# Three more modulation tiles ahead of the first gathers, the second half's keys behind them, and stages listed in parts, in a two-layer PEER trunk on one core

## The chip, the core and the metric

One core of one Trainium2 chip runs the whole program in one launch. The metric is the device time of one execution in microseconds (us), the median of three runs; beside it one execution was taken by the hardware profiler. Everything is float32.

## What is computed

The reference, cut to what matters here (SEQ is 256, D_MODEL 1024, two layers; layer 0 has attention and pooling as its mixer, layer 1 a gated convolution):

```python
def reference(x, c, ...):
    c_act = jax.nn.silu(c)
    for layer in range(DEPTH):
        mod = c_act @ ada_w[layer] + ada_b[layer]
        sh1, sc1, g1, sh2, sc2, g2 = split(mod, 6)
        h = rms_norm(x, norm_mix_g[layer]) * (1.0 + sc1) + sh1
        if layer % 2 == 0:
            q, k, v, u = split(h @ ab_w_in)
            q = rms_norm(q per head); k = rms_norm(k per head)
            y = concatenate([dilated_sliding_attention(q, k, v), multiscale_pool(u)]) @ ab_w_out
        else:
            y = short_gated_conv(h, conv_w_in, conv_w, conv_w_out)
        x = x + g1 * y
        h = rms_norm(x, norm_ffn_g[layer]) * (1.0 + sc2) + sh2
        x = x + g2 * peer_ffn(h, peer_w_q, peer_key1, peer_key2, peer_u, peer_v)
    return x

def peer_ffn(h, w_q, key1, key2, u_tab, v_tab):   # per chunk of 128 tokens
    q = h @ w_q                                   # 8 heads of 2 x 128
    v1, i1 = top_k(q[first half] @ key1.T, 16);  v2, i2 = top_k(q[second half] @ key2.T, 16)
    vs, ci = top_k(v1[:, None] + v2[None, :], 16)
    expert = e1 * 128 + e2;  g = softmax(vs)
    act = gelu(einsum('td,thkd->thk', h, u_tab[expert]))
    return einsum('thk,thkd->td', g * act, v_tab[expert])
```

## The kernel before, in words

**Work and tiles.** 128 partitions hold 128 tokens, so the 256 tokens are two chunks (c = 0, 1; "the second half" is chunk 1). A visit v is one chunk in one layer: 0 and 1 in layer 0, 2 and 3 in layer 1. Each visit gathers 128 x 128 expert rows of 8 KB (u and v side by side) in 128 gather steps, one step n being one indirect DMA of 1 MB into one of 9 slots of `ring` (`fetch`, L555). For a step VectorE makes the dot products with `hrep` (`gather`, L1337), ScalarE the gelu and the weights (L1099, L1105), and TensorE adds the weighted rows into PSUM (`add_rows`, L903). The fetch of step n waits until TensorE has added step n - 9.

**What sets the order.** `order` (L171 to L187) is one list of stages. Each engine's program goes through that list and emits its own share of each stage, so every engine works strictly in that order. Up to the first `gather` the list is written out by hand ("the front"); after that `lane` (L127) lays stages between gather steps, spread by the costs in `COST` (L61). A stage such as `("query", v, h)` stands for the matmuls on TensorE and, at the same place in the list, for the read of their PSUM bank on ScalarE. `fills` (L202) says which of the 8 PSUM banks a stage fills; the semaphores `full` and `free` of a bank count fills and reads.

**Weights.** SyncE loads every 1 MB weight tile into one of 3 slots of `wring` (`load`, L510), in the order in which the stages use them (`source`, L256), and waits before a load until the tile of three loads before was used (`wait_wring_used`, L484 to L500).

**Modulation.** The 24 tiles `(layer, i)` of `mod` (12 a layer, 512 columns of `ada_w`, 2 MB each) are made in three ways: with `modpart` and `mod` on TensorE (two loads; 8 matmuls, a copy by ScalarE, then 4 thin matmuls or 2 wide ones), with `dmod` on VectorE for `VECTOR_TILES` (L53: two loads, 8 multiply-adds of 128x512) or with `pmod` on GpSimd for `POOL_TILES` (16 loads of 512 KB for 4 tiles). Layer 1's other tiles are laid between gather steps of visits 0 and 1 (`mods`, L71; L160, L152).

**The front.** `in(i, c)` projects chunk c to queries, keys, values and pooling input (i = 0, 1, 2, 3). `qknorm(c)` normalizes queries and keys on VectorE (L1205), `qkT` transposes them, `score`, `probT`, `value`, `attout` and `attT` are the attention, `outp` and `out` the output projection, `outread` adds it to x, `norm` and `normT` make `hT`. Then `query`, `key`, `route`, `pick` and `relay` make the expert indices of a head, on which the first fetches wait. Before, `in(1, 1)` (the second half's keys), `qknorm(1)` and `qkT(1, .)` stand in the front (L176 to L179); `attention(1)` runs between gather steps of visit 0 (L154).

## Time and profile before

| | |
|---|---|
| median of 3 runs | 1680.12 us (1672.97 to 1681.55) |
| the profiled execution, its own time | 1674.54 us |
| its span, first to last instruction | 1672.5 us |
| mean granted TensorE clock | 0.786 |
| busy: TensorE, VectorE, GpSimd, ScalarE | 1174.3, 1077.1, 719.4, 473.6 us |
| moved by DMA | 667.85 MB, mean 399 GB/s |

The span is from the first to the last instruction of the profiled execution; 2 us of its time lie around it. Of the three runs one lies at the profiled one and two are 6 to 7 us above it. The granted clock is a share of 2.4 GHz. No engine is busy for the whole span; the busy share of the DMA engines is 0.9 or more in most of the 40 slices.

### The profile page before, as it was taken

To read this page: it belongs to the slowest core of one execution; us is meant where nothing else is said; L and a number is where in the kernel's file an instruction comes from. 1 tells how busy PE (TensorE), PEld (TensorE's weight loads), DVE (VectorE), ACT (ScalarE), POOL (GpSimd) and SP (SyncE) were. 2 spreads that over 40 slices of the span, in tenths; PEclk is the share of its full clock that TensorE was granted. 3 is DMA by queue.
4 is the path that set the end of the run, shared out by engine and by line. 5 is a ranking of instruction groups with operands and counts; after the bars stand their busy time and mean duration, and the time that the engine had idled before them with its cause. 6 is when DMAs were issued, how large, how long until landed. Compare 5 with 4: busy or idle time off the path is not lost.

```text
span 1672.5 us, 19523 instructions
## 1 busy us (share of the span) xinstructions
PE 1174.3 (70%) x6632; PEld 482.0 (29%) x6632; DVE 1077.1 (64%) x2444; ACT 473.6 (28%) x1495; POOL 719.4 (43%) x624
## 2 busy tenths in 40 slices
PE   6978876767776686676766698776687766555665
PEld 2446422223222242332213166222223211101100
DVE  2675567764555686766586764766566777777754
ACT  1312542322232232222233221232233322322221
POOL 0897434543343343344444422344344545444441
PEclk8998787787777687778867799887788777777765
DMA  9974989999999999999999999999999999999995
GB/s 382 355 272 165 393 332 421 417 421 421 421 421 420 421 420 421 421 421 421 421 420 418 420 421 420 409 397 421 421 421 421 420 422 420 420 421 421 421 418 233
DMA packets 94007, 667.85 MB, mean 399 GB/s; under 512 B 10556, under 2 KB 11068, under 8 KB 14036
## 3 DMA queue, kind: packets, MB, share of 16 engines
q0 software_dynamic: 76032, 545.29, 78.9%
q1 hardware_dynamic: 17876, 121.32, 18.1%
q8 instruction: 52, 0.85, 0.2%
q14 instruction: 47, 0.39, 0.1%
HBM read 665.52 MB, written 1.05 MB: 399 GB/s over the span
## 4 chain that ended last, share of the span: by engine, by line
DMA 37%; PE 32%; DVE 18%; issue 6%; ACT 5%; POOL 1%; ACTq 0%; DVEq 0%; SPq 0%; POOLq 0%
DMA t_ring<-in_uv,t_ids 34%; PE p_t L860 6%; DVE t_ring L1347 6%; PE p_a L915 5%; PE p_b L915 5%; PE p_a L842 3%; PE p_b L842 2%; PE p_a L726 2%; DMA t_wring<-in_ada 2%; ACT L1099 1%; ACT t_wt L1105 1%; DMA t_wring<-in_w_conv 1%; POOL t_ring L579 1%; DVE t_modsum L1167 1%; PE p_t L898 1%
## 5 line engine op out<-in xcount | busy, mean ns | idle before, releaser
L579 POOL DMA_INDIRECT t_ring<-in_uv,t_ids x512 | 577.4, 1128 | 873.2 <-PE p_a L915 449.0
L1347 DVE CUSTOM_DVE_ANT_0 t_ring<-t_ring,t_hrep 128x1024 f32<-128x1024 f32 x512 | 629.6, 1247 | 417.7 <-DMA t_ring<-in_uv,t_ids 250.8
L915 PE MATMUL p_b<-t_ring,t_wt 128*32 128x512 f32 x1024 | 344.0, 842 | 239.7 <-ACT t_wt L1105 238.2
L915 PE MATMUL p_a<-t_ring,t_wt 128*32 128x512 f32 x1024 | 324.4, 783 | 209.3 <-ACT t_wt L1105 207.9
L1099 ACT ACTIVATE t_gel<-t_dots 128x1 f32<-128x1 f32 x512 | 102.8, 201 | 631.6 <-DVE t_dots L1347 628.8
L1105 ACT ACTIVATE t_wt<-t_wg,t_gel 128x32 f32<-128x32 f32 x512 | 164.5, 321 | 105.8 <-PE p_a L915 33.4
L915 PEld LDWEIGHTS p_b<-t_ring,t_wt 128*32 128x32 f32 x1024 | 42.5, 125 | 481.4 <-ACT t_wt L1105 477.9
L915 PEld LDWEIGHTS p_a<-t_ring,t_wt 128*32 128x32 f32 x1024 | 41.9, 121 | 400.3 <-ACT t_wt L1105 387.2
L860 PE MATMUL p_t<-t_hT,t_wring 128*128 128x128 f32 (+1 forms) x768 | 124.6, 323 | 4.0 <-ACT t_hT L982 2.3
L860 PEld LDWEIGHTS p_t<-t_hT,t_wring 128*128 128x128 f32 x768 | 112.1, 201 | 33.1 <-issue 23.4
L1099 ACT ACT_TABLE_LOAD x35 | 44.9, 1283 | 52.8 <-DVE t_dots L1347 52.5
L638 POOL TENSOR_SCALAR t_ring<-t_ring,t_silu 128x512 f32<-128x512 f32 x28 | 51.0, 1823 | 2.3 <-DMA t_ring<-in_ada 0.3
L1167 DVE SCALAR_TENSOR_TENSOR t_modsum<-t_wring,t_silu,t_modsum 128x512 f32<-128x512 f32 x42 | 46.2, 1099 | 8.3 <-DMA t_wring<-in_ada 6.9
L842 PE MATMUL p_b<-t_hT,t_wring 128*128 128x128 f32 x384 | 46.1, 281 | 3.9 <-DMA t_wring<-in_w_conv 3.4
L842 PEld LDWEIGHTS p_a<-t_hT,t_wring 128*128 128x128 f32 x384 | 46.9, 205 | 5.8 <-issue 5.8
L1292 DVE MAX8 t_v<-t_S 128x8 f32<-128x128 f32 x64 | 18.7, 292 | 46.4 <-ACT t_S L1065 46.3
L842 PE MATMUL p_a<-t_hT,t_wring 128*128 128x128 f32 x384 | 47.6, 289 | 0.0
L842 PEld LDWEIGHTS p_b<-t_hT,t_wring 128*128 128x128 f32 x384 | 44.6, 196 | 8.9 <-issue 7.4
L1347 DVE DVE_READ_ACCUMULATOR2_ANT t_dots<- 128x1 f32 x512 | 41.9, 82 | 0.0
L898 PE MATMUL p_t<-t_ident,t_hT 128*32 128x128 f32 x1024 | 39.7, 288 | 0.9 <-ACT t_modsum L953 0.7
L1072 ACT ACT_TABLE_LOAD x30 | 38.5, 1283 | 0.5
L885 PEld LDWEIGHTS p_s<-t_idg,t_ident 128*32 128x32 f32 x1024 | 30.5, 142 | 25.5 <-issue 24.6
(180 smaller groups left out, 1128.4 us busy)
## 6 DMA issues: line engine op xcount, KB each, us to landing
t_wring<-in_ada SPq DMA_DIRECT2D x40, 1024.0 KB, 10.4
t_wring<-in_w_q SPq DMA_DIRECT2D x24, 1024.0 KB, 10.3
t_wring<-in_w_conv SPq DMA_DIRECT2D x24, 1024.0 KB, 11.3
t_wring<-in_w_out SPq DMA_DIRECT2D x16, 1024.0 KB, 9.0
t_ring<-in_ada POOLq DMA_DIRECT2D x16, 512.0 KB, 6.3
t_ring<-in_uv,t_ids POOLq DMA_INDIRECT x512, 18.1
t_hrep<-in_w_in SPq DMA_DIRECT2D x4, 1024.0 KB, 11.6
t_ring<-in_w_in SPq DMA_DIRECT2D x4, 1024.0 KB, 26.3
```

The costliest lines, as they stand in the source:

```text
L579: nc.gpsimd.indirect_dma_start(out=ring[:, u % RING, :], out_offset=None, in_=a[f"uv{v // CHUNKS}"], in_offset=bass.IndirectOffsetOnAxis(a ...
L638: link(nc.gpsimd.tensor_scalar(rows, rows, silu32[:, 2 * p + q, 31:32], None, ALU.mult))
L726: last = nc.tensor.matmul(bank[:, :], hT[:, kk, c * P:(c + 1) * P], w[:, k, :], start=kk == 0, stop=kk == KC - 1)
L842: last = nc.tensor.matmul(bank[:, at_:at_ + P], w[:, j, k, :], hT[:, k, c * P:(c + 1) * P], start=k == 0, stop=k == KC - 1)
L860: last = nc.tensor.matmul(bank[:, s * n:(s + 1) * n], w[:, s, k, :], hT[:, k, 0:T] if both else hT[:, k, c * P:(c + 1) * P], start=k == 0, ...
L898: last = nc.tensor.matmul(bank[BLK * s:BLK * s + BLK, j * P:(j + 1) * P], hT[:, 4 * half + j, t:t + BLK], ident[:, :], start=True, stop=Tr ...
L915: last = nc.tensor.matmul(bank[BLK * b:BLK * b + BLK, :], wt[:, n % 2, s, :], ring[:, u % RING, D + half * NT:D + (half + 1) * NT], start= ...
L1072: nc.scalar.activation(egate[:, n % 2, :], egate[:, n % 2, :], ACT.Exp, accum_out=gsum[:, n % 2:n % 2 + 1]).then_inc(gexp, 1)
L1099: nc.scalar.activation(gel[:, n % 2, :], dots[:, n % 2, :], ACT.Gelu).then_inc(gelued, 1)
L1105: last = nc.scalar.activation(wt[:, n % 2, s, :], wg[:, (PH * v + u // PK) % 2, u % PK, :], ACT.Copy, scale=gel[:, n % 2, s:s + 1])
L1167: last = nc.vector.scalar_tensor_tensor(out=modsum[:, i % 2, :], in0=w[:, q, :], scalar=scale, in1=modsum[:, i % 2, :], op0=ALU.mult, op1= ...
L1347: last = nc.vector.tensor_tensor_reduce(out=ring[:, u % RING, 0:D], in0=ring[:, u % RING, 0:D], in1=hrep[:, v % CHUNKS, u % QUAD, :], scal ...
```

## The change

It does three things.

1. Keys of the second half: `in(1, 1)`, `qknorm(1)` and `qkT(1, .)` leave the front and are laid ahead of `attention(1)` between gather steps (the lane moves from gather stages 1 to 17 to 2 to 18 of two steps each). For that chunk 1's queries and keys lie in `keep` instead of ring slot 2, so the third fetch waits on `qkT(0, 1)` alone.
2. Modulation: tile (0, 7) goes from VectorE to TensorE, and the tiles (1, 0), (1, 1) and (1, 6) go from between the gather steps into the front (`GAP_TILES`), with banks 2 and 3.
3. Stages in parts: what ScalarE or VectorE does behind a stage of another engine is a stage of its own (`normscale`, `maxes`, `exps`, `queryread`, `keyread`, `relayread`, ...) with a cost of its own in `COST`, and a reader is listed ahead of whatever fills its bank next. Attention's batches are laid so that each starts three places behind the one before. In the front most readers still stand right behind their stage.

The amount of loads, gathers and matmuls is the same. The diff, cut to its core:

```diff
-VECTOR_TILES = [(0, i) for i in (4, 5, 6, 7, 8, 9)]
+VECTOR_TILES = [(0, i) for i in (4, 5, 6, 8, 9)]
 POOL_TILES = [(1, 2), (1, 3), (0, 10), (0, 11)]
 PIECES = 4
+GAP_TILES = [(1, 0), (1, 1), (1, 6)]
...
-        tiles = [2 * part + half for part in parts for half in range(2)]
+        tiles = [2 * part + half for part in parts for half in range(2) if (layer, 2 * part + half) not in GAP_TILES + POOL_TILES]
...
+    parts = {"norm": ("normscale",), "normT": ("normTread",), "score": ("maxes", "exps"), "probT": ("probTread",),
+             "attT": ("attTread",), "query": ("queryread",), "key": ("keyread",), "relay": ("relayread",)}
+    readers = {"normT": "normTread", "score": "maxes", "probT": "probTread", "attT": "attTread", "query": "queryread",
+               "key": "keyread", "relay": "relayread"}
+    def whole(stages):
+        return [(name, *s[1:]) for s in stages for name in (s[0], *parts.get(s[0], ()))]
     def normed(v, which):
-        return [("norm", v, which), ("normT", v, which, 0), ("normT", v, which, 1)]
+        return [("norm", v, which), ("normscale", v, which), ("normT", v, which, 0), ("normT", v, which, 1),
+                ("normTread", v, which, 0), ("normTread", v, which, 1)]
...
-        steps = [("score", c, 0), ("score", c, 1)]
-        for j in range(n):
-            steps += [("probT", c, j), ("value", c, j)] + ([("score", c, j + 2)] if j + 2 < n else [])
-        return steps + [("attout", c), ("attT", c)]
+        names = ("score", "maxes", "exps", "probT", "probTread", "value")
+        start = [(i + 3 * j, j, name) for j in range(n) for i, name in enumerate(names)]
+        return [(name, c, j) for _, j, name in sorted(start, key=lambda one: (one[0], one[1]))] + \
+            [("attout", c), ("attT", c), ("attTread", c)]
...
-            lane(attention(1) + projection(1) + normed(1, 1), g0 + 1, g0 + 17)
+            late = [("in", 1, 1), ("qknorm", 1), ("qkT", 1, 0), ("qkT", 1, 1)]
+            lane(late + attention(1) + projection(1) + normed(1, 1), g0 + 2, g0 + 18)
...
-    order += [("score", 0, 0), ("mod", 0, 5), ("pool", 0), ("score", 0, 1), next(d), ("in", 0, 1), ("probT", 0, 0), next(d)]
-    order += [("poolout", 0), ("value", 0, 0), ("mod", 0, 6), ("in", 1, 1), next(d), ("probT", 0, 1), next(d)]
-    order += [("value", 0, 1), ("outp", 0, 0), ("mod", 0, 7), ("attout", 0), ("in", 3, 1), next(d), next(d), ("attT", 0)]
-    order += [("mod", 0, 8), next(d), ("outp", 0, 1), next(d), ("mod", 0, 9), ("out", 0, 0), ("qknorm", 1), ("out", 0, 1)]
-    order += [("qkT", 1, 0), ("qkT", 1, 1), ("pool", 1), ("poolout", 1)]
-    order += [("outread", 0, 0), ("outread", 0, 1), ("norm", 0, 1)] + [("mod", *tile) for tile in POOL_TILES[:2]] + normed(0, 1)[1:]
-    first = routing(0, [0])
-    order += queries(0, [0]) + first[:-1] + [("in", 2, 1)] + queries(0, [1]) + first[-1:]
+    order += [("score", 0, 0), ("mod", 0, 5), ("pool", 0), ("score", 0, 1), next(d), ("modpart", 0, 7), ("probT", 0, 0), next(d)]
+    order += [("poolout", 0), ("value", 0, 0), ("outp", 0, 0), ("mod", 0, 6), ("probT", 0, 1), ("mod", 0, 7), next(d)]
+    order += [("value", 0, 1), ("in", 0, 1), ("attout", 0), next(d), ("attT", 0)]
+    order += [("outp", 0, 1), ("mod", 0, 8), next(d), ("in", 3, 1), next(d), ("mod", 0, 9), ("out", 0, 0), ("out", 0, 1)]
+    order += [("outread", 0, 0), ("outread", 0, 1)] + [("modpart", *GAP_TILES[0]), ("pool", 1), ("poolout", 1), ("mod", *GAP_TILES[0])]
+    order += [("norm", 0, 1), ("modpart", *GAP_TILES[1])] + [("mod", *tile) for tile in POOL_TILES[:2]] + normed(0, 1)[1:]
+    order += [("mod", *GAP_TILES[1])]
+    first = routing(0, [0])[:-1]
+    order += queries(0, [0]) + [("modpart", *GAP_TILES[2])] + first[:-1] + [("in", 2, 1), ("mod", *GAP_TILES[2])]
+    order += queries(0, [1]) + first[-1:]
+    order = whole([s for s in order if s[0] not in sum(parts.values(), ())])
...
+    laid, order, reader_of = order, [], {}
+    emitted = set()
+    for stage in laid:
+        if stage in emitted:
+            continue
+        for b, _ in fills(stage):
+            if b in reader_of and reader_of[b] not in emitted:
+                order.append(reader_of[b])
+                emitted.add(reader_of[b])
+        order.append(stage)
+        emitted.add(stage)
+        if stage[0] in readers:
+            reader_of[fills(stage)[0][0]] = (readers[stage[0]], *stage[1:])
...
-        qk = ring[:, 2, :].rearrange("p (c n) -> p c n", c=CHUNKS)
-        sq = ring[:, 3, 0:1024]
+        qk = (ring[:, 2, 0:1024], keep[:, 6144:7168])
+        sq = (ring[:, 3, 0:1024], keep[:, 7168:8192])
...
-                    wait_full(pool, "qkT", 1, 1)
+                    wait_full(pool, "qkT", 0, 1)
```

How the order moves at three places, as lists of instructions (matmuls: output, inputs, shape, count).

TensorE at the end of the front, before, from the output projection of chunk 0 (L823) to the projection of the second half's values (L726):

```order
L823 MATMUL p_a<-t_wring,t_keep 128x512 x4
L823 MATMUL p_b<-t_wring,t_keep 128x512 x4
L734 MATMUL p_t<-t_ident,t_ring 128x128 x8
L746 MATMUL p_t<-t_ring 128x128 x8
L754 MATMUL p_t<-t_ring 128x128 x4
L698 MATMUL p_b<-t_ones,t_ring 128x1 x8
L710 MATMUL p_t<-t_ident,t_hm 128x128 x8
L860 MATMUL p_t<-t_hT,t_wring 128x128 x16
L874 MATMUL p_s<-t_keyT,t_qb 128x128 x2
L726 MATMUL p_b<-t_ring,t_hT 128x512 x8
```

and now (line numbers of the changed file: L856 is `out`, L707 `modpart`, L731 `mod`, L743 `normT`, L893 `query`, L759 `in`):

```order
L856 MATMUL p_a<-t_wring,t_keep 128x512 x4
L856 MATMUL p_b<-t_wring,t_keep 128x512 x4
L707 MATMUL p_b<-t_wring,t_silu 32x512 x8
L779 MATMUL p_t<-t_ring 128x128 x8
L787 MATMUL p_t<-t_ring 128x128 x4
L731 MATMUL p_b<-t_ones,t_modsum 128x1 x4
L707 MATMUL p_b<-t_wring,t_silu 32x512 x8
L731 MATMUL p_b<-t_ones,t_ring 128x1 x8
L743 MATMUL p_t<-t_ident,t_hm 128x128 x8
L731 MATMUL p_b<-t_ones,t_modsum 128x1 x4
L893 MATMUL p_t<-t_hT,t_wring 128x128 x16
L907 MATMUL p_s<-t_keyT,t_qb 128x128 x2
L707 MATMUL p_b<-t_wring,t_silu 32x512 x8
L759 MATMUL p_b<-t_ring,t_hT 128x512 x8
```

The transposes of `qkT(1, .)` are gone, and three `modpart` groups, each with its `mod`, stand ahead of and between the two queries.

VectorE at the same place, before, the end of `qknorm(1)` (L1213, L1214) up to the start of `norm(0, 1)` (L1199):

```order
L1214 TENSOR_TENSOR t_ring<-t_ring,t_small 128x1024
L1256 TENSOR_TENSOR t_hm<-p_a,t_grow 128x512
L1259 TENSOR_TENSOR t_x<-t_x,t_hm 128x512
L1256 TENSOR_TENSOR t_hm<-p_b,t_grow 128x512
L1259 TENSOR_TENSOR t_x<-t_x,t_hm 128x512
L1199 ISA t_hm,t_small<-t_x 128x1024
L1199 ISA t_small 128x1
```

and now, from the last `mod` of layer 0's vector tiles (L1215, L1219):

```order
L1219 SCALAR_TENSOR_TENSOR t_modcol<-t_modcol,t_cols 128x4
L1289 TENSOR_TENSOR t_hm<-p_a,t_grow 128x512
L1292 TENSOR_TENSOR t_x<-t_x,t_hm 128x512
L1289 TENSOR_TENSOR t_hm<-p_b,t_grow 128x512
L1292 TENSOR_TENSOR t_x<-t_x,t_hm 128x512
L1215 TENSOR_TENSOR t_modcol<-p_b,t_cols 128x4
L1232 ISA t_hm,t_small<-t_x 128x1024
```

`qknorm(1)` (16 instructions) is gone, and one `mod` read (L1215) stands ahead of the norm (L1232).

TensorE in the first gather steps, before (L915 adds rows, L766 is `score`, L860 `query`, L774 `probT`):

```order
L766 MATMUL p_s<-t_keep 128x256 x2
L915 MATMUL p_a<-t_ring,t_wt 32x512 x2
L766 MATMUL p_s<-t_keep 128x256 x2
L915 MATMUL p_a<-t_ring,t_wt 32x512 x2
L860 MATMUL p_t<-t_hT,t_wring 128x128 x16
L915 MATMUL p_a<-t_ring,t_wt 32x512 x2
L774 MATMUL p_t<-t_ident,t_keep 128x128 x4
```

and now (L948 adds rows, L759 is `in(1, 1)`, L893 `query`, L918 `relay`, L907 `key`, L767 `qkT`, L799 `score`):

```order
L759 MATMUL p_b<-t_hrep,t_hT 128x512 x8
L893 MATMUL p_t<-t_hT,t_wring 128x128 x16
L948 MATMUL p_a<-t_ring,t_wt 32x512 x2
L918 MATMUL p_s<-t_idg,t_ident 32x8 x16
L948 MATMUL p_a<-t_ring,t_wt 32x512 x4
L907 MATMUL p_s<-t_keyT,t_qb 128x128 x2
L948 MATMUL p_a<-t_ring,t_wt 32x512 x2
L767 MATMUL p_t<-t_ident,t_keep 128x128 x4
L948 MATMUL p_a<-t_ring,t_wt 32x512 x2
L767 MATMUL p_t<-t_ident,t_keep 128x128 x4
L799 MATMUL p_s<-t_keep 128x256 x2
L948 MATMUL p_a<-t_ring,t_wt 32x512 x4
```

The projection and a query stand between the rows of the fourth and the fifth gather step; the scores of the second half start after nine steps instead of two.

## Rows read from the trace of the kernel before

**Rows 1.** The page: DMA over the span, in 40 slices.

```profile
DMA  9974989999999999999999999999999999999995
GB/s 382 355 272 165 393 332 421 417 421 421 421 421 420 421 420 421 421 421 421 421 420 418 420 421 420 409 397 421 421 421 421 420 422 420 420 421 421 421 418 233
DMA packets 94007, 667.85 MB, mean 399 GB/s; under 512 B 10556, under 2 KB 11068, under 8 KB 14036
```

**Rows 2.** Busy time by stretch (count): PE, PEld, DVE, ACT, POOL; clock, DMA share, GB/s.

```profile
0.00:70.00 70.00, 54.55 (x186) 24.19 (x187) 29.58 (x66) 16.15 (x36) 25.14 (x23) 0.90 0.98 394
70.00:170.00 100.00, 83.56 (x415) 51.61 (x417) 64.50 (x118) 20.32 (x61) 80.92 (x59) 0.90 0.63 220
170.00:220.00 50.00, 38.87 (x361) 20.20 (x352) 29.74 (x77) 27.10 (x62) 19.35 (x20) 0.80 1.00 407
220.00:250.00 30.00, 23.75 (x116) 8.71 (x116) 20.61 (x51) 11.30 (x32) 11.07 (x10) 0.89 0.82 303
250.00:1650.00 1400.00, 962.09 (x5541) 376.29 (x5540) 922.33 (x2122) 395.57 (x1293) 582.89 (x515) 0.77 1.01 419
1650.00:1672.50 22.50, 11.53 (x28) 1.03 (x24) 10.38 (x16) 3.14 (x12) 0.00 (x0) 0.58 0.17 72
```

**Rows 3.** SyncE, weight loads in the front: start, duration, idle before.

```profile
66.57 15.70 SPq L518 DMA_DIRECT2D t_wring<-in_ada  x3
...
125.80 10.10 SPq L518 DMA_DIRECT2D t_wring<-in_w_q  x3
155.38 11.97 SPq L518 DMA_DIRECT2D t_wring<-in_w_out  x2
```

**Rows 4.** Weight loads between 40 and 200 us, issue to landing.

```profile
DMA to landing us min/median/max: 4.8/6.3/22.3
```

**Rows 5.** TensorE in the front: start, duration, what, idle before.

```profile
25.42 1.06 PE L674 MATMUL p_b<-t_wring,t_silu 128*32 128x512 f32 x8
...
88.58 8.83 PE L726 MATMUL p_b<-t_hrep,t_hT 128*128 128x512 f32 x16 [0.33 <-DVE t_modcol L1182]
...
103.02 0.95 PE L698 MATMUL p_b<-t_ones,t_modsum 128*128 128x1 f32 x8
...
131.94 3.60 PE L823 MATMUL p_b<-t_wring,t_keep 128*128 128x512 f32 x8
...
149.34 6.00 PE L860 MATMUL p_t<-t_hT,t_wring 128*128 128x128 f32 x32 [2.27 <-ACT t_hT L982]
...
156.38 7.03 PE L726 MATMUL p_b<-t_ring,t_hT 128*128 128x512 f32 x16
163.25 3.73 PE L860 MATMUL p_t<-t_hT,t_wring 128*128 128x128 f32 x32
...
188.21 1.92 PE L915 MATMUL p_a<-t_ring,t_wt 128*32 128x512 f32 x4
```

**Rows 6.** VectorE in the front.

```profile
127.39 1.21 DVE L1209 TENSOR_TENSOR t_ring<-t_ring 128x1024 f32<-128x1024 f32 x1
...
134.16 1.63 DVE L1214 TENSOR_TENSOR t_ring<-t_ring,t_small 128x1024 f32<-128x1024 f32 x1
...
139.16 1.23 DVE L1199 CUSTOM_DVE_ANT_0 t_hm<-t_x 128x1024 f32<-128x1024 f32 x1
```

**Rows 7.** GpSimd: the first fetch.

```profile
169.74 1.04 POOL L579 DMA_INDIRECT t_ring<-in_uv,t_ids  x1 [12.26 <-issue]
```

**Rows 8.** Busy time in the first 120 us of gathers, columns as above.

```profile
170.00:290.00 120.00, 89.57 (x581) 38.52 (x572) 78.82 (x199) 47.55 (x123) 48.08 (x44) 0.82 0.96 386
```

**Rows 9.** The chain that ended last, from 223 us.

```profile
224.18 1.14 DVE t_ring L1347
225.45 4.32 issue
229.77 0.69 DVE t_keep L1243
```

**Rows 10.** TensorE later: the rows of one gather step.

```profile
201.17 1.05 PE L915 MATMUL p_a<-t_ring,t_wt 128*32 128x512 f32 x4
```

More of the change, by code:

```diff
@@ L59 @@
 COLUMN_PARTS = {0: 0, 1: 1, 3: 2, 4: 3}
[L61 to L62 removed]
+COST = {"modpart": 2.2, "dmod": 3.0, "outp": 3.5, "mod": 1.2, "norm": 4.0, "normT": 1.5, "in": 7.0, "out": 7.0, "outread": 1.4, "hrep": 2.0,
+        "query": 3.0, "queryread": 1.0, "keyread": 1.0, "maxes": 1.2, "exps": 1.2, "probTread": 1.0, "attTread": 1.0, "relayread": 0.2, "normscale": 1.0, "normTread": 1.0, "qknorm": 4.0, "qkT": 1.2, "pool": 1.6, "poolout": 1.2, "key": 0.6, "score": 1.2, "probT": 1.0, "value": 1.0, "attout": 1.0, "attT": 1.0, "conv": 10.5,
         "convread": 2.8, "route": 2.3, "pick": 3.0, "relay": 1.0, "wg": 0.1, "finish": 3.0}
@@ L113, in queries @@
     def queries(v, heads):
[L114 removed]
+        return whole([s for h in heads for s in (("query", v, h), ("key", v, h))[int(h >= SHARED and v % CHUNKS == 1):]])
     def routing(v, heads):
@@ L118, in routing @@
         for h in heads:
-            steps += [("route", v, h, k) for k in range(3)] + [("pick", v, h), ("relay", v, h)]
+            steps += [("route", v, h, k) for k in range(3)] + [("pick", v, h), ("relay", v, h), ("relayread", v, h)]
         return steps
@@ L187, in trunk @@
     order += [("finish", VISITS - 1)] + at[VISITS * GG]
-    nth, counts, when = {}, {}, {}
-    for n, stage in enumerate(order):
-        when[stage] = n
-        nth[stage] = counts[stage[0]] = counts.get(stage[0], -1) + 1
-    routes = [stage for stage in order if stage[0] == "route" and stage[3] == 2]
-    keys_in_order = [stage for stage in order if stage[0] == "key"]
-    summed_tiles = [stage for stage in order if stage[0] == "mod" and stage[1:] not in POOL_TILES]
-    queries_in_order = [stage for stage in order if stage[0] == "query"]
     T0, T1, S0, S1 = range(4, 8)
@@ L246, in fills @@
         return []
+    laid, order, reader_of = order, [], {}
[11 more added lines that the diff above has]
+            reader_of[fills(stage)[0][0]] = (readers[stage[0]], *stage[1:])
+    nth, counts, when = {}, {}, {}
+    for n, stage in enumerate(order):
+        when[stage] = n
+        nth[stage] = counts[stage[0]] = counts.get(stage[0], -1) + 1
+    routes = [stage for stage in order if stage[0] == "route" and stage[3] == 2]
+    keys_in_order = [stage for stage in order if stage[0] == "key"]
+    summed_tiles = [stage for stage in order if stage[0] == "mod" and stage[1:] not in POOL_TILES]
+    queries_in_order = [stage for stage in order if stage[0] == "query"]
     place, filled_n = {}, [0] * 8
@@ L1371, in finish @@
                 dve.wait_ge(x_summed, nth["finish", v] + 1)
-            stages = {"dmod": dmod, "mod": mod_, "norm": norm, "qknorm": qknorm, "score": score, "attout": attout, "outread": outread,
+            stages = {"dmod": dmod, "mod": mod_, "norm": norm, "qknorm": qknorm, "maxes": score, "attout": attout, "outread": outread,
                       "convread": convread, "route": route, "pick": pick, "gather": gather,
```

33 lines of the change are left out of this document (15 added, 18 removed).

## Prediction

> **What bounds the kernel now.** I read the page's 40 slices first. From the seventh slice on the DMA engines are full and move 421 GB/s almost to the end, while no compute engine is near full [rows 1]; so after about 250 us the kernel waits for bytes, and bytes alone set its pace. Then I cut the span into stretches [rows 2] and asked of each what it lacks against 421 GB/s. From 0 to 70 us the rate is 394, a lack of 70 x 27 / 421 = 4.5 us. From 70 to 170 us it is 220, a lack of 100 x 201 / 421 = 47.7 us. From 170 to 220 us it is 407 (1.7 us), from 220 to 250 us 303, which is 30 x 118 / 421 = 8.4 us. From 250 to 1650 us it is 419 (some 6 us in 1400), and the tail behind the last fetch lacks 22.5 x 349 / 421 = 18.7 us. With 667.85 MB / 421 GB/s = 1586 us for the bytes that makes 1673, the span. So the kernel's time is its bytes plus what the DMA engines lack, and an edit that leaves the bytes alone can only change the lacks. The large one is the front: 100 us with 20 MB of unused DMA, ended by the first fetch at 169.7 us [rows 7].
>
> **What holds the front.** SyncE's loads wait, not the DMA engines: three loads took from 66.6 to 82.3 us, because each wants the slot of the tile three before it [rows 3]. On TensorE the front is a chain of projections (7.0 us each when warm, 8.8 for the second half's keys, half of it at the lower clock), 3.6 us for half an output projection and 1.0 us for a `mod` [rows 5]. At its end VectorE works on `qknorm(1)` from 127.4 to 135.8 us, and the norm of chunk 0 starts at 139.2 us behind it [rows 6]; the first query then starts at 149.3 and the second ends at 167.0 us [rows 5]. The granted clock is 0.90 in that stretch [rows 2], so most, not all, of it is at 2.4 GHz.
>
> **Term 1, six loads moved into the lack.** (1, 0), (1, 1) and (1, 6) are 3 x 2 loads of 1024 KB, 6.29 MB. Now they share the full stretch after 250 us; then they lie where 20 MB are free. 6.29 MB / 421 GB/s = **14.9 us saved**, if the front stays as long. It is fully paid only if nothing new starves the DMA later. Their matmuls and copies leave TensorE and ScalarE between gathers, where these are not the bound: nothing.
>
> **Term 2, the end of the front.** I walk it with the rows' prices and on the clock of the trace of before. Up to the second score batch at 76.5 us nothing changes. Tile (0, 7) on TensorE costs two halves of 1.06 us each [rows 5], at the lower clock some 1.8 times that, by the ratio of 1.92 to 1.05 us for the rows of one gather step [rows 5, 10], and frees VectorE of a tile. But its loads stand between the two halves of `dmod(0, 6)` in SyncE's order, so the second half's load is issued when the first half is done, at 82.3 us, as the row of that time shows for the load after it [rows 3]. It lands 6.3 us later, the median [rows 4], and the tile is done at about 92 us instead of 87. Behind it come on TensorE: `mod`, a transpose, `mod`, values (3 to 4 us), the queries-side projection `in(0, 1)` (7.0, to 103), `outp` (3.6, to 107), `mod` (1.0), `in(3, 1)` (7.0, to 115). The last VectorE tile ends at about 118, its `mod` at 119, and the two halves of `out` (2 x 3.6) at 126 us. Before, they ended at 131.9 + 3.6 = 135.5 us: 9 us gained, from 8.8 us of keys and one VectorE tile that are gone.
> Half of that is given back at once. `modpart(1, 0)` needs a load that can only be issued when the first `out` half is done (122), so it ends near 129.5; then pooling (3 to 4 us) and `mod(1, 0)` (1.0) to 134. VectorE's order has the read of that `mod` ahead of the norm, so the norm starts at 135 us, against 139.2: 4 us gained, though `qknorm(1)`'s 8.4 us are gone. The first query starts at about 145 (149.3 before). Between it and the relay there are now `modpart(1, 6)` (2.1 us, 3.9 at the lower clock by that ratio) and its `mod` (1.0), and the projection waits for the bank's copy (0.6): 3.7 us more. So the first fetch is issued at about 169 us, **1 us earlier**. GpSimd isn't late for it: before, it sat idle for 12.3 us ahead of that fetch [rows 7], and its own work is unchanged. The bounds: if the loads land in 4.8 us, the fastest of [rows 4], and the added groups hide in waits, 6 us earlier; if all three added groups run at 1.2 GHz (3 x 1.8 more) and some loads land late, 8 us later. I take the median landing, since DMA is not full here.
> What the Trainium skill says of a load, in "DMA: Bandwidth & Descriptors", section "Anatomy of one DMA", is about 2.0 us plus the bytes at 436 GB/s, so about 4.4 us for 1 MB. The median of [rows 4] is 1.9 us above that. By that rule the front would end some 3 us earlier and the sum would be 1658 instead of 1661; I go by the row, as the gather queue and GpSimd's own pieces share the engines.
>
> **Term 3, the first gather steps.** They get more work. VectorE gets `qknorm(1)`, 8.4 us [rows 6]: 78.8 of 120 us busy [rows 8] become 87.2, or 73%. TensorE gets `in(1, 1)` and a query in a row between the rows of the fourth and the fifth step: 7.0 + 3.7 us warm, and if the clock is at its lower level, where a step's rows take 1.92 instead of 1.05 us [rows 5, 10], about 13 + 7 = 20 us. While they run no ring slot is released. The cover is the ring: 9 slots of 1.05 MB are 22.4 us of DMA at 421 GB/s. It covers the block, but afterwards VectorE is 8.4 us behind. Against that stands the order of the attention: before, 8.4 us were lost from 220 to 250 us, and the chain there shows VectorE issuing nothing for 4.3 us ahead of `attout` [rows 9], because four batches stand close together and each engine waits inside its own list; now each batch starts three places later and the readers have places of their own. I set the two against each other and take **2 us more** lost. Ends: all of the present 10 us of lack between 170 and 250 us gone (-10), or 12 us more. Later the stages in parts can't gain, as DMA is full there (6 us lost in 1400), and the tail has the same list but for a few places: 0, with the same cover.
>
> **Sum.** -14.9 - 1 + 2 = -13.9 us, on the profiled execution's own 1674.5 us: 1660.6. That execution lies low among those shown; its middle with the three runs is 1677.3, the median of the runs 1680.1. I expect the new median in the middle of such a scatter: 1677.3 - 13.9, so **1663.5 us**. What a measurement of this kernel can tell from no change is about 0.5%, 8.4 us.
>
> **The rivals.**
> *A. The waits in the gathers go with the split.* The lack from 170 to 250 us disappears: -14.9 - 1 - 10 = -26, 1651. For it: 4.3 us of waiting in one place [rows 9], VectorE a third idle [rows 8]. Against: the work there grows by 8.4 us.
> *B. The ring starves.* in(1, 1), the query at the lower clock (20 us) and `qknorm(1)` (8.4 us) follow one another for the seventh row; 28.4 - 22.4 = 6 us of DMA are lost, and 6 more as the attention, now 3 us of gather stages later, meets the next query: -14.9 - 1 + 12 = -4, 1673. For it: the clock is 0.80 from 170 to 220 us [rows 2], so part of it is at half. Against: the row waits for the projection, not for the query.
> *C. The front becomes bound by its three weight slots (slower).* The six added loads stand in SyncE's order ahead of the queries' weights. If each pair is waited for in full, the path grows by 3 x (6.3 + 2.1) = 25.2 us, and if the work taken out had only filled waits, nothing comes back: -14.9 + 25.2 = +10.3, 1688. It needs the first fetch later than 169.7 + 14.9 = 184.6 us to lose at all, and 193 us to lose measurably. For it: SyncE waited for used slots all through the front [rows 3]. Against: the loads overlap with pooling, the norm and the queries, and the query weights were in place long before 149 us.
> *D. The change doesn't bring the loads forward.* The front has room, but SyncE's order could merely push the query and output weights into the gathers. Then the bytes before the first fetch are as before, 0 us: 1677. Against: every load up to the fourth query's waits only on work that the front must finish.
>
> **How the numbers follow.** Forecast 0.52, A 0.15, B 0.17, C 0.08, D 0.08. Faster by over 0.5%: the forecast but for its slow edge, and A: 0.68 with a small part of B. Within 0.5%: most of B, D and that edge, 0.24. Slower: C, 0.08. The range goes from A's time to beyond B and D: 1650 to 1680, leaving C and the outer edges out.
>
> **What would show it.** Right: the first fetch at 165 to 173 us; the rate from 70 us to the first fetch at about 280 GB/s instead of 220 (6.3 MB more); the norm of chunk 0 at about 135 us behind a `mod` read; in the gathers up to 290 us a lack of 8 to 16 us, with 421 GB/s from then on; span about 1659. Wrong: a first fetch after 180 us (C), no added bytes before it (D), a lack over 20 us between 170 and 300 us (B), or under 4 us there (A).

## The result and the profile after

The changed kernel takes 1681.99 us (median of 20 runs, 1675.11 to 1688.66), the kernel before 1674.44 us (20 runs, 1669.42 to 1682.05). The ratio is 1.0037, 95% interval 1.0025 to 1.0050: **slower by 0.4%**, 7.6 us, where 13.9 us less were forecast. It lies 2 us above the range.

The page after, with the rows that answer to [rows 1]:

```profile
DMA  9887887999999999999999999999999999999995
GB/s 382 349 306 280 330 342 265 421 422 421 421 421 420 421 421 421 421 420 417 421 421 420 421 421 419 416 421 419 421 418 417 409 421 419 417 421 422 421 419 236
DMA packets 94007, 667.85 MB, mean 398 GB/s; under 512 B 10556, under 2 KB 11068, under 8 KB 14036
```

The same bytes, and from the eighth slice on about the same 421 GB/s. The third and fourth slice, the front, rose from 272 and 165 to 306 and 280; the fifth to seventh, the first gathers, fell from 393, 332 and 421 to 330, 342 and 265. So the loads were brought forward, and the rate was lost right behind. The stretches after, cut at 70 us, at the first fetch and 130 us behind it (columns as in [rows 2]):

```profile
0.00:70.00 70.00, 53.54 (x181) 23.68 (x182) 27.61 (x64) 16.15 (x36) 23.61 (x23) 0.88 0.98 392
70.00:176.90 106.90, 87.12 (x475) 52.36 (x477) 49.03 (x99) 19.84 (x56) 78.20 (x58) 0.90 0.73 264
176.90:306.90 130.00, 98.44 (x612) 45.42 (x601) 81.77 (x207) 51.56 (x132) 47.09 (x44) 0.82 0.87 342
306.90:1653.10 1346.20, 904.12 (x5362) 359.72 (x5362) 903.28 (x2050) 383.31 (x1261) 546.55 (x500) 0.77 1.01 420
```

The kernel before, cut the same way, has this row for its first 130 us of gathers:

```profile
169.70:299.70 130.00, 97.81 (x647) 41.68 (x638) 85.04 (x209) 54.38 (x143) 52.60 (x47) 0.80 0.96 388
```

Turned into the time that the DMA engines lack against 421 GB/s, as in the prediction: the front (70 us to the first fetch) lacks 106.9 x 157 / 421 = 39.9 us, 47.6 before; the first 130 us of gathers lack 130 x 79 / 421 = **24.4 us, 10.2 before**. The first 70 us and the last 25 us differ by 0.3 us or less each. The long rest reads 420 against 419 GB/s, and one GB/s there is 3.2 us, so nothing is read from it.

**The front.** TensorE after (start, duration, what, idle before and its releaser):

```profile
90.80 5.98 PE L839 MATMUL p_a<-t_wring,t_keep 128*128 128x512 f32 x8 [6.13 <-DMA t_wring<-in_w_out]
...
121.86 5.38 PE L856 MATMUL p_a<-t_wring,t_keep 128*128 128x512 f32 x8
127.08 3.60 PE L856 MATMUL p_b<-t_wring,t_keep 128*128 128x512 f32 x8
131.56 1.06 PE L707 MATMUL p_b<-t_wring,t_silu 128*32 128x512 f32 x8 [0.88 <-DVE t_hm L1289]
136.06 1.63 PE L707 MATMUL p_b<-t_wring,t_silu 128*32 128x512 f32 x8 [3.44 <-DMA t_wring<-in_ada]
...
142.39 0.95 PE L731 MATMUL p_b<-t_ones,t_modsum 128*128 128x1 f32 x8
...
153.23 5.56 PE L893 MATMUL p_t<-t_hT,t_wring 128*128 128x128 f32 x32 [0.88 <-issue]
...
175.27 0.44 PE L918 MATMUL p_s<-t_idg,t_ident 128*32 128x8 f32 x32
```

The output projection ends at 130.7 us (135.5 before, 126 forecast); the second half of `modpart(1, 0)` waits 3.4 us for its load; its `mod` (L731) follows at 142.4. VectorE's read of that `mod`, ahead of the norm in its list:

```profile
143.45 0.16 DVE L1215 TENSOR_TENSOR t_modcol<-p_b,t_cols 128x4 f32<-128x4 f32 x1 [10.96 <-PE p_b L731]
143.53 1.41 DVE L1232 CUSTOM_DVE_ANT_0 t_hm<-t_x 128x1024 f32<-128x1024 f32 x1
```

It waits 11 us, and the norm starts at 143.5 us, 4.4 later than before and 8.5 later than forecast. SyncE's loads of that tile and the next waited for slots at the same time, and took longer to land than before, by the issues from 40 to 200 us (KB each, median us to landing; 6.0 us for 9 such loads before):

```profile
120.92 12.09 SPq L551 DMA_DIRECT2D t_wring<-in_ada  x4
```

```profile
t_wring<-in_ada SPq DMA_DIRECT2D x15, 1024.0 KB, 8.1
```

**The first gathers.** TensorE and VectorE, then GpSimd, which issues the fetches:

```profile
203.85 9.23 PE L759 MATMUL p_b<-t_hrep,t_hT 128*128 128x512 f32 x16
212.91 3.73 PE L893 MATMUL p_t<-t_hT,t_wring 128*128 128x128 f32 x32
...
253.29 1.12 PE L807 MATMUL p_t<-t_ident,t_keep 128*128 128x128 f32 x4 [7.63 <-ACT t_keep L1055]
```

```profile
213.81 1.23 DVE L1242 TENSOR_TENSOR t_keep<-t_keep 128x1024 f32<-128x1024 f32 x1 [5.74 <-ACT t_keep L1023]
...
258.29 0.69 DVE L1263 TENSOR_TENSOR t_keep<-p_s,t_keep 128x512 f32<-128x512 f32 x1 [8.31 <-PE p_s L799]
...
270.04 0.69 DVE L1276 TENSOR_TENSOR t_keep<-p_b,t_att 128x512 f32<-128x512 f32 x1 [5.66 <-PE p_b L819]
```

```profile
176.90 1.04 POOL L612 DMA_INDIRECT t_ring<-in_uv,t_ids  x1 [17.87 <-issue]
...
217.91 0.93 POOL L612 DMA_INDIRECT t_ring<-in_uv,t_ids  x1 [11.31 <-PE p_a L948]
...
256.54 0.94 POOL L612 DMA_INDIRECT t_ring<-in_uv,t_ids  x1 [9.54 <-PE p_a L948]
```

The first group is the projection of the late keys and the query behind it, 13 us without a gather row. GpSimd waits 11.3 us for a row (L948), and the DMA engines have too little to move. It is the same again 40 us later, in the attention of the second half (the rows of the change, by 20 us):

```profile
210.00:230.00 20.00, 16.70 (x114) 8.26 (x114) 13.85 (x36) 7.27 (x26) 6.02 (x6) 0.96 0.71 272
250.00:270.00 20.00, 15.93 (x77) 7.59 (x78) 5.22 (x10) 11.14 (x27) 4.31 (x4) 0.50 0.58 207
270.00:290.00 20.00, 19.59 (x86) 10.60 (x86) 10.82 (x24) 4.09 (x16) 5.29 (x6) 0.93 0.85 302
```

The first row lacks 20 x 149 / 421 = 7.1 us, the two others together 15.8 us. Before, only the attention's stretch lacked anything much: from 210 to 250 us, at 341 and 317 GB/s, 8.7 us. So about 7 us came in at each place. In the second the transposes of the probabilities (L807) wait 7.6 us for ScalarE's exponentials, which stand in its list behind a gelu that waits for VectorE; VectorE's `maxes` (L1263) waits 8.3 us for scores that TensorE has behind those transposes; and the dots, gelus and rows of gathers that landed long ago stand in all three lists behind these waits.

### The profile page after: what moved, and what is told of

It reads as the page before. It is cut to its first block, busy times and chain, and to the rows that moved or that the text cites. A ratio compares the mean times of both kernels' runs of the same rounds, so it can differ in the third digit from the quotient of the medians.

```text
span 1678.1 us, 19549 instructions
## 1 busy us (share of the span) xinstructions
PE 1155.4 (69%) x6648; PEld 482.5 (29%) x6648; DVE 1073.6 (64%) x2436; ACT 474.5 (28%) x1498; POOL 695.5 (41%) x624
## 3 DMA queue, kind: packets, MB, share of 16 engines
HBM read 665.52 MB, written 1.05 MB: 397 GB/s over the span
## 4 chain that ended last, share of the span: by engine, by line
DMA 44%; PE 28%; DVE 17%; issue 6%; ACT 5%; POOL 1%; ACTq 0%; DVEq 0%; SPq 0%; POOLq 0%
DMA t_ring<-in_uv,t_ids 40%; DVE t_ring L1380 6%; PE p_t L893 5%; PE p_a L948 4%; PE p_b L948 3%; PE p_a L875 3%; PE p_a L759 2%; PE p_b L875 2%; DMA t_wring<-in_ada 2%; DMA t_wring<-in_w_conv 1%; PE p_b L759 1%; ACT L1132 1%; PE p_t L931 1%; POOL t_ring L612 1%; ACT t_wt L1138 1%
## 5 line engine op out<-in xcount | busy, mean ns | idle before, releaser
L612 POOL DMA_INDIRECT t_ring<-in_uv,t_ids x512 | 558.1, 1090 | 898.0 <-PE p_a L948 463.9
L948 PE MATMUL p_b<-t_ring,t_wt 128*32 128x512 f32 x1024 | 340.8, 839 | 241.5 <-ACT t_wt L1138 240.1
L948 PE MATMUL p_a<-t_ring,t_wt 128*32 128x512 f32 x1024 | 303.6, 784 | 206.6 <-ACT t_wt L1138 205.4
L948 PEld LDWEIGHTS p_b<-t_ring,t_wt 128*32 128x32 f32 x1024 | 41.8, 125 | 483.3 <-ACT t_wt L1138 479.3
L948 PEld LDWEIGHTS p_a<-t_ring,t_wt 128*32 128x32 f32 x1024 | 40.1, 121 | 381.4 <-ACT t_wt L1138 365.2
L893 PE MATMUL p_t<-t_hT,t_wring 128*128 128x128 f32 (+1 forms) x768 | 123.0, 321 | 5.6 <-ACT t_hT L1015 2.9
L893 PEld LDWEIGHTS p_t<-t_hT,t_wring 128*128 128x128 f32 x768 | 111.1, 199 | 33.0 <-issue 22.9
L671 POOL TENSOR_SCALAR t_ring<-t_ring,t_silu 128x512 f32<-128x512 f32 x28 | 46.4, 1658 | 7.1 <-DMA t_ring<-in_ada 5.2
L931 PE MATMUL p_t<-t_ident,t_hT 128*32 128x128 f32 x1024 | 46.2, 317 | 3.5 <-issue 3.5
L931 PEld LDWEIGHTS p_t<-t_ident,t_hT 128*32 128x32 f32 x1024 | 39.2, 126 | 15.0 <-issue 13.6
L1200 DVE SCALAR_TENSOR_TENSOR t_modsum<-t_wring,t_silu,t_modsum 128x512 f32<-128x512 f32 x35 | 35.4, 1011 | 9.3 <-DMA t_wring<-in_ada 8.1
L707 PE MATMUL p_b<-t_wring,t_silu 128*32 128x512 f32 x128 | 23.2, 824 | 19.6 <-DMA t_wring<-in_ada 18.0
```

The costliest lines, as they stand in the source:

```text
L612: nc.gpsimd.indirect_dma_start(out=ring[:, u % RING, :], out_offset=None, in_=a[f"uv{v // CHUNKS}"], in_offset=bass.IndirectOffsetOnAxis(a ...
L671: link(nc.gpsimd.tensor_scalar(rows, rows, silu32[:, 2 * p + q, 31:32], None, ALU.mult))
L893: last = nc.tensor.matmul(bank[:, s * n:(s + 1) * n], w[:, s, k, :], hT[:, k, 0:T] if both else hT[:, k, c * P:(c + 1) * P], start=k == 0, ...
L931: last = nc.tensor.matmul(bank[BLK * s:BLK * s + BLK, j * P:(j + 1) * P], hT[:, 4 * half + j, t:t + BLK], ident[:, :], start=True, stop=Tr ...
L948: last = nc.tensor.matmul(bank[BLK * b:BLK * b + BLK, :], wt[:, n % 2, s, :], ring[:, u % RING, D + half * NT:D + (half + 1) * NT], start= ...
L1200: last = nc.vector.scalar_tensor_tensor(out=sums_of(layer, i), in0=w[:, q, :], scalar=scale, in1=sums_of(layer, i), op0=ALU.mult, op1=ALU.add)
```

## Experiments

The change has three parts that can be switched apart: the keys behind the first gathers (K), the tiles in the front (G), the stages in parts (S). The first five kernels take them apart. "Lack" is the DMA's in the first 130 us of gathers, from each run's own windows. It comes from one profiled execution each and scatters by some 2.5 us: e14, whose extra work lies behind that stretch, reads 12.7 us where the kernel before reads 10.2.

**e1_only_split.** S alone: the diff without the late keys and with `GAP_TILES = []`.

> The kernel before with the stages in parts alone (lists, costs and the laying of the second half's attention; front's work, tiles and keys as before). Theory 1 (the split makes the attention a longer relay: a gather step and a pick stand between maxes and exps, so that TensorE waits in its list for ScalarE): the lack against 421 GB/s from the first fetch to 300 us rises from 10 to about 18 to 20 us, the time by 0.4 to 0.6%, and TensorE shows waits over 5 us ahead of probT. Rival (the split is harmless, the keys in the gathers cost everything): lack 8 to 12 us, time within 0.15% of before.

Measured: 0.9997 (0.998 to 1.0013), 1673.57 us, lack 10.2 us: the rival. The split by itself neither costs nor gains anything that can be measured here.

**e2_only_keys.** K alone. Besides the edit shown, `in(0, 1)` stands some stages later in the front, as in the change:

```diff
-            lane(attention(1) + projection(1) + normed(1, 1), g0 + 1, g0 + 17)
+            late = [("in", 1, 1), ("qknorm", 1), ("qkT", 1, 0), ("qkT", 1, 1)]
+            lane(late + attention(1) + projection(1) + normed(1, 1), g0 + 2, g0 + 18)
```

> The kernel before with the second half's keys behind the first gathers alone (attention in whole stages, tiles as before). Theory 1: first fetch 6 to 9 us earlier (160 to 164 us), since 8.8 us of TensorE and 8.4 us of VectorE leave the front and no load comes in; the gathers lose half of it again, lack 14 to 18 us up to 300 us; time 0 to 0.3% less. Rival: lack over 25 us, time 0.3% or more above before.

Measured: **1.0109** (1.0085 to 1.0134), 1692.24 us, lack 26.9 us, first fetch at 169.5 us (169.7 before). The rival again. The front lost 8.8 us of TensorE and 8.4 us of VectorE work and became no shorter. Why, TensorE shows; in the first two lines it waits for VectorE's tiles:

```profile
85.48 1.87 PE L728 MATMUL p_b<-t_ones,t_modsum 128*128 128x1 f32 x8 [5.17 <-DVE t_modsum L1197]
...
125.33 1.58 PE L728 MATMUL p_b<-t_ones,t_modsum 128*128 128x1 f32 x8 [4.63 <-DVE t_modsum L1197]
126.77 6.52 PE L853 MATMUL p_a<-t_wring,t_keep 128*128 128x512 f32 x8
```

The last `mod` comes at 125.3 us without the keys and at 125.8 with them, and `qknorm(1)` had lain beside the output projection (the first `out` half at 126.8 us in both).

**e3_only_tiles.** G alone: `VECTOR_TILES`, `GAP_TILES` and the front's tiles as in the change, `in(1, 1)` and `qknorm(1)` in the front.

> The kernel before with the three tiles (and tile (0, 7) on TensorE) in the front alone, keys in the front as before. Theory 1: the rate from 70 us to the first fetch rises as in the changed kernel, the first fetch comes at 182 to 188 us, and the lack in the gathers stays at 10 us; time between -0.2% and +0.2%. Rival (the front is bound by TensorE and VectorE, not by its loads, so the three tiles hide): first fetch at 174 to 178 us, time 0.5% less.

Measured: **0.9940** (0.9921 to 0.9959), 1664.57 us; front's lack 35.5 us, lack 8.6 us, first fetch at 173.8 us: the rival.

**e4_keys_and_tiles.** K and G, whole stages.

> The changed kernel with whole stages and the attention laid as before (keys late, tiles in the front). Theory 1: first fetch as in the changed kernel (176 to 178 us), lack from there to 300 us about 15 us instead of 24, time 0.3 to 0.7% below the changed kernel, so about 0.1 to 0.3% below before. Rival (keys cost everything): within 0.15% of the changed kernel, 0.3 to 0.5% above before.

Measured: 1.0054 (1.003 to 1.0077), 1683.54 us, lack 29.0 us. Theory 1 missed; over e3 the late keys cost 1.14%, as much as alone.

**e5_tiles_and_split.** G and S, keys in the front.

> The changed kernel with the second half's keys back in the front (tiles in the front, stages in parts). Theory 2 (the keys cost everything, the tiles gain, the split is worth nothing): lack from 170 to 300 us 8 to 13 us, time 0.5 to 0.7% below before, as with the tiles alone. Rival (with tiles the split's longer relay costs as well): 0.2% or less below before.

Measured: 0.9938 (0.9916 to 0.9959), 1666.81 us, lack 9.6 us. The parts add up: +1.09 - 0.60 - 0.03 = +0.46%, measured 0.37%.

**e6_dummy_projection** and **e7_dummy_norm.** What of the keys costs? The kernel before, with a second key projection (8 matmuls, its bank read by one short copy) behind gather step 4, or a second key norm (16 instructions) behind step 6; the results go nowhere and nobody waits for them:

```diff
+    i = order.index(("gather", 0, 4)) + 1
+    order[i:i] = [("xin", 1)]
```

> The kernel before with one more projection of the second half's keys (8 matmuls of 128x512, its output read by one small copy and used nowhere) on TensorE behind the fourth gather step, ahead of the third head's query, where the change puts the real one. Theory 2a (each engine's added time there is lost in about its own length, since the gathers start with an empty reserve): 7 to 9 us more lack between 170 and 300 us, +0.4 to +0.6%. Theory 2b (only the block on TensorE matters, as it holds the ring slots): 14 us or more, +0.9%. Theory 2c (only VectorE matters): 0 to 2 us.

Measured: 1.0043 (1.0025 to 1.0061), 1682.19 us, lack 17.0 us: theory 2a for TensorE's work.

> The kernel before with the operations of one more qknorm (16 instructions on VectorE, on data used nowhere) behind the sixth gather step. Theory 2a: 5 to 8 us more lack between 170 and 300 us, +0.3 to +0.5%. Theory 2b: 0 to 2 us. Theory 2c: 14 us or more, +0.9%.

Measured: 1.0005 (0.9988 to 1.0022), 1677.71 us, lack 14.5 us. By its time VectorE's work costs nothing that can be told, against theory 2a; its lack, 4.3 us more than before, is little above that scatter.

**e8_norm_late_only.** As e2, `in(1, 1)` back in the front (behind `mod(0, 8)`), norm and transposes late.

> The kernel with the keys late alone, but the projection in(1, 1) back in the front: only qknorm(1), qkT(1, 0) and qkT(1, 1) stand behind the first gathers, with whole stages and no moved tiles. Theory 2a: about half of the loss of 18 us is gone, lack from 170 to 300 us about 18 us, time +0.4 to +0.6% against before. Theory 2b: the loss is gone, within 0.15%. Theory 2c: nothing gained, +1%.

Measured: 1.0076 (1.0053 to 1.0099), 1688.92 us, lack 18.5 us, and the front's lack 52.2 us (47.6 before): over a third of its loss in DMA time lies there, so the ratio tells little of the gathers.

**e9_keys_at_first_fetch.** As e2, with `in(1, 1)` ahead of gather step 0, `qknorm(1)` ahead of step 1, the transposes ahead of step 2.

> The kernel with the keys late alone (whole stages, no moved tiles), but the projection in(1, 1) stands right behind the first fetches, ahead of the first gather step's rows, qknorm(1) ahead of the second step and qkT(1, .) ahead of the third; the attention then starts at the fifth step instead of the tenth. Theory 3 (the full ring is a reserve of about 22 us that is there once; the attention takes some 44 us whenever it runs and has to end while the reserve lasts, so what counts is how late it ends): lack in the first 130 us of gathers 15 to 20 us instead of 27, time 0.3 to 0.7% above before instead of 1.1%. Rival (the added work costs its own length wherever it stands): lack 25 to 28 us, time 1.0 to 1.2% above before.

Measured: **1.0152** (1.0121 to 1.0184), 1701.85 us, lack 35.8 us. Both theories missed: the earliest place is the worst. VectorE shows it, at the key norm:

```profile
188.72 1.23 DVE L1244 TENSOR_TENSOR t_keep<-t_keep 128x1024 f32<-128x1024 f32 x1 [10.21 <-ACT t_keep L1025]
```

It waits 10.2 us for a projection laid one step ahead, and all dots but the first stand behind it. Its attention starts at gather step 4 and has 27 steps to the norm of chunk 1, as many as before, so a pressed attention isn't what costs here.

**e10_tile7_on_vector, e11_norm_ahead_of_mod, e12_four_tiles.** Can the front be had cheaper? e10 is e3 with tile (0, 7) back on VectorE and the projections of the front where they were before; e11 is e5 with `norm(0, 1)` ahead of `modpart(1, 0)` and its `mod`; e12 is e11 with (1, 7) in the front too.

> The tiles alone in the front, keys in the front, whole stages, but tile (0, 7) stays on VectorE as before. If the move of (0, 7) to TensorE helps the front, the first fetch is later than with the tiles alone (173.8) by 2 to 5 us and the gain falls from 0.6 to 0.3-0.5%; if the load order it brings (its loads between the halves of (0, 6)) costs what it saves, the first fetch stays at 171 to 175 us and the gain at 0.6%.

Measured: 0.9998 (0.9971 to 1.0025), 1676.32 us, front's lack 38.8 us, lack 18.5 us. Its front is 3 us worse, its gathers 10 us, perhaps for the reason in the last section, so this run doesn't price the tile.

> Tiles in the front and stages in parts, keys in the front (as in e5), but VectorE's norm(0, 1) stands ahead of the tile (1, 0)'s modpart and of its mod read. If that read holds the norm, as the changed kernel's trace shows by the wait of TensorE for the tile's load ahead of it, the first fetch comes 3 to 6 us earlier than in e5 (177.5) and the time falls by another 0.2 to 0.4%, to 0.8 to 1.0% below before. Rival (the first query then waits for other things, its weights above all): no change against e5.

Measured: 0.9957 (0.9934 to 0.998), 1668.69 us. The norm started at 133.0 us instead of 143.9 in e5, and the first fetch came at 177.2 instead of 177.5 us. So VectorE's wait ahead of the norm (5.8 us in e5, 11.0 in the change) was not what the first query waited for: TensorE comes to the transposes of that norm (L743) only at 148.2 us, behind the `modpart` and `mod` stages of the added tiles.

> As e11 and with a fourth tile, (1, 7), in the front: its modpart behind in(2, 1), its mod behind the second query. 2.1 MB more before the gathers are worth 5.0 us; if the front grows by less than that (3 us of TensorE, its loads in free slots of time), 0.1 to 0.3% below e11. Rival: each further tile pushes the second query's weights and the first fetch by 5 us or more, and nothing is left of the gain.

Measured: 0.9934 (0.991 to 0.9959), 1664.75 us, front's lack 33.5 us. With e3 and e5 it is among the best kernels here, all three about 0.6% below the kernel before and not told apart, nor clearly from e11.

**e13 to e16.** The works alone, in the first steps, came to less than the late keys. e13 is both extra works together (behind steps 4 and 6), e14 both behind steps 40 and 42. e15 and e16 are e2 with the keys spaced by hand. A lane counts in places of two gather steps, and so do the expectations of e15 to e17; in gather steps the lists read:

| | projection | key norm | transposes | first score to `attout` | norm of chunk 1 |
|---|---|---|---|---|---|
| before, e13, e14 | front | front | front | 2 to 13 | 29 |
| the change | 4 | 6 | 8, 9 | 9 to 20 | 31 |
| e2 | 4 | 7 | 9 | 10 to 19 | 32 |
| e15 | 2 | 10 | 12, 13 | 14 to 22 | 32 |
| e16 | 4 | 12 | 16, 17 | 18 to 24 | 33 |
| e17, e18 | front | front | front | 14 to 22 | 32 |

The edit of e15:

```diff
+            lane([("in", 1, 1)], g0 + 1, g0 + 2)
+            lane([("qknorm", 1)], g0 + 5, g0 + 6)
+            lane([("qkT", 1, 0), ("qkT", 1, 1)], g0 + 6, g0 + 7)
+            lane(attention(1) + projection(1) + normed(1, 1), g0 + 7, g0 + 18)
```

> The kernel before, with both pieces of extra work whose results are used nowhere: the key projection's 8 matmuls once more behind gather step 4 and the key norm's 16 VectorE instructions once more behind step 6; nobody waits for either. Theory Sum of work: the two add up, 1.0043 + 0.0005, so 1.004 to 1.006, and the loss in the first 130 us of the gathers is about 10.2 + 6.8 + 4.3 = 21 us of the DMA's time. Rival (the two together outgrow the room of the first steps, so that the keys' 1.0109 is nothing but their work): 1.009 to 1.012, loss of 26 us or more.

Measured: 1.0030 (1.0011 to 1.0049), 1682.86 us, lack 16.7 us: a little under the sum of work, far under the rival.

> The same two pieces of extra work, the projection behind gather step 40 and the norm behind step 42 of the first visit, where the windows of the kernel before show 419 GB/s of 421. Theory Place: the ring there is full and the engines have reserve, so ratio 0.998 to 1.0015. Rival (work of TensorE and VectorE costs its length anywhere in the gathers): 1.004 to 1.006.

Measured: **1.0002** (0.9987 to 1.0018), 1677.23 us, lack 12.7 us. The same work behind steps 40 and 42 costs 5.6 us less by the medians. It isn't shown to be free: the interval reaches +3 us, and the page of e14 reads 405 and 407 GB/s in the eighth and ninth slice, where this work lies, against 417 and 421 before, 2.6 us more of lack. So place counts; what the amount alone costs is at most about 3 us.

> The keys late as in e2_only_keys, but laid by hand: projection behind gather step 1, norm behind step 5, transposes behind step 6, attention lane from step 7 to 18 instead of from about step 6. Theory Waits (engines that work in order wait at the norm for the projection, with dots of landed gathers behind it): the wait ahead of the norm goes, the ratio falls from 1.0109 to 1.004 to 1.007. Rival (the work and the later attention cost, not the wait ahead of the norm): 1.009 to 1.013.

Measured: 1.0087 (1.006 to 1.0114), 1690.85 us, lack 23.5 us. The norm of the keys, eight steps behind the projection, waits for nothing now,

```profile
211.27 1.22 DVE L1241 TENSOR_TENSOR t_keep<-t_keep 128x1024 f32<-128x1024 f32 x1
```

and 0.2% of 1.1% went, within the intervals. The ratio lies above the 1.004 to 1.007 of the theory of that one wait.

> As e15, with the projection behind gather step 2, norm behind step 6, transposes behind step 8, attention lane from step 9 to 18, so that the attention's own stages stand closer together. Theory Waits: no wait ahead of the norm and of the transposes, but closer stages in the attention, 1.006 to 1.010. Rival: the later attention costs more than the waits removed, 1.011 to 1.015.

Measured: 1.0093 (1.0067 to 1.0119), 1691.87 us, lack 25.3 us. Between the two expected ranges' edges; no better than e15.

**e17_attention_later** and **e18_attention_later_both_dummies.** The kernel before, keys in the front, with e15's last line alone (attention, projection and norm of the second half over 22 gather steps instead of 32); then with both extra works too. These stand behind gather steps 1 and 5, the real ones of e15 behind 2 and 10; the expectation of e18 takes the two for the same places, which they are not.

> The kernel before, keys in the front, with only the second half's attention, projection and norm laid from gather step 7 to 18 instead of from 1 to 17, the steps of e15. Theory Crowding (stages of seventeen steps pressed into eleven make the engines wait on one another with dots behind them): 1.004 to 1.007, loss in the first 130 us of the gathers about 17 us of the DMA's time instead of 10. Rival (the keys' own dependences cost, an attention laid later costs nothing): 0.998 to 1.002, loss of 10 us.

Measured: **1.0056** (1.0035 to 1.0077), 1684.62 us, lack 15.4 us.

> As e17, and the two pieces of extra work whose results are used nowhere, the projection behind gather step 1 and the norm behind step 5, where e15 has the real ones. Theory Crowding: work and crowding together make the whole of e15, 1.007 to 1.010, loss of 22 to 25 us. Rival (dependences): 1.003 to 1.005.

Measured: **1.0101** (1.0086 to 1.0116), 1691.52 us, lack 25.3 us. No key is late in either, and e18 costs what late keys cost. In e18's profile (first fetch at 177.1 us) and e13's (176.0) the front lacks 54 and 53 us against 47.6 before, although its list is the same, so what the front has in their times stays open. The windows of e17 and of e18, 130 us from the first fetch, beside 388 GB/s before:

```profile
170.00:300.00 130.00, 96.51 (x629) 41.49 (x620) 83.92 (x206) 50.80 (x130) 49.83 (x46) 0.78 0.92 371
```

```profile
177.10:307.10 130.00, 97.35 (x604) 43.94 (x592) 81.91 (x201) 46.67 (x123) 47.11 (x44) 0.82 0.86 339
```

In neither are the engines busier than before in that stretch (TensorE 96.5 and 97.4 us against 97.8, VectorE 83.9 and 81.9 against 85.0, ScalarE 50.8 and 46.7 against 54.4), even with the extra work of e18; what grew is the missing rate, and with it the waits between engines.

## Why the prediction was wrong

- **What bounds the kernel** (bytes plus lacks): held. With the lacks after, 4.8 + 39.9 + 24.4 us and some 22 us behind them, the bytes' 1586 us make 1677, the span being 1678.1.
- **Term 1, -14.9 us**: the bytes came as forecast. From 70 us to the first fetch 264 x 106.9 = 28.2 MB were moved, 220 x 99.7 = 21.9 before: 6.3 MB. The rate was 279 GB/s from 70 to 170 us, with 280 forecast; up to the later first fetch it is 264.
- **Term 2, first fetch 1 us earlier**: missed; 176.9 instead of 169 us. The step that failed is "9 us gained, from 8.8 us of keys and one VectorE tile that are gone". e2 took the keys out and gained 0 (three more kernels with its front, e9, e15 and e16, have their first fetch at 167.5 to 172.0 us): that work lay beside waits for VectorE's tiles. The output projection ended 4.8 us earlier. That the tile did this is likely and not shown: in the six profiles with the tile on TensorE it ended at 127.2 to 134.9 us, in thirteen of the others at 134.5 to 145.3, but in e10, with the tile on VectorE, at 129.8. Then `modpart(1, 0)` ended 8 us behind the forecast, 4.7 of them from the output projection and 3.4 of waiting for its load: from 110 us to the first fetch 13 loads instead of 8 are issued into the three slots, and from 40 to 200 us loads landed in 7.8 instead of 6.3 us in the median. That is rival C's mechanism at under a third of its price. What followed was right (relay 22.0 us behind the query, 18.8 before; 3.3 more, 3.7 forecast). Seven profiles of kernels with the front's list of before have their first fetch from 168.8 to 177.1 us (e1, with the same stages split, at 166.3), so one profile tells 7 us of it only in part; four with the tiles in the front (the change, e3 to e5) lie from 172.7 to 177.5. The means are 3.4 us apart: the whole part G is worth 0.6%, 10 us, where 14.9 + 1 were forecast for the front with the keys gone. The Trainium skill's "DMA: Bandwidth & Descriptors", section "Anatomy of one DMA", gives 2.0 us plus the bytes at 436 GB/s, fitted on transfers that GpSimd issues; for 1 MB that is an estimate of about 4.4 us. The loads here are SyncE's and share the engines, and the trace has 8.1 us for the 15 of them from `ada`, further from that figure than the 6.3 us that I went by.
- **Term 3, 2 us more**: the step that decided. It measured 14.2 us (24.4 against 10.2), just beyond its upper end of 12; a lack over 20 us was the sign set for rival B. Two parts of it failed. The first is "The cover is the ring: 9 slots of 1.05 MB are 22.4 us ... It covers the block". The block took 13 us, not 20, and wasn't covered: by 204.6 us 13 fetches (13.6 MB) had been issued, and from the first of them to 203.9 us the engines moved 27.0 x 403 = 10.9 MB, so by this estimate some 3 MB, 7 us, were still under way. The other slots held rows that had landed and weren't used yet. From 210 to 230 us 7.1 us were lost. The second is the 2 us net: I weighed the added work against a gain by the split that doesn't exist (e1: 0.9997, lack 10.2 us as before), and left out what the four new stages do to `attention(1)` behind them, whose stretch lost 15.8 us, 7 more than before. It comes later, and it is pressed: from the first score to the norm of chunk 1 there were 27 gather steps, now 22, in e2 22 and in e17 18. e13 prices the work at 0.30%, e17 later and closer stages at 0.56%, e18 both at 1.01%; e15, with real keys, is 0.87%. How the 1.1% of e2 and the change divides is shown only roughly: their stages are pressed less than in e17, but stand closer to what they wait for (5.7 us ahead of the key norm), e17 doesn't tell a later attention from a closer one, and e9, with 27 steps, costs most of all (1.52%).
- **The rivals**: A fell with e1. B said 6 + 6 us more lack and 1673 us, and about 7 + 7 came, at its two places. Its mechanism, a ring that runs empty behind the block and an attention that comes later, is in the trace; its size is partly luck, as two errors cancelled: the chain was 13 us, with the norm beside the query (both start at 213 to 214 us), not 28.4, and the cover about 7 us, not 22.4. C came in part. I treated them as alternatives; they came together, and -14.9 + 7.2 + 14.2 = +6.5 us is what was measured within its error (7.6 in the medians, 5.6 in the spans). D fell with Term 1.
